# A wait for the landing of an earlier row gather ahead of each row gather on GpSimd

## The chip, the cores and the metric

The kernel runs on the 8 cores of one Trainium2 chip, each with its own part of the result. The metric is the device time in microseconds (us) of the slowest core. Engines are TensorE (PE in the profile), VectorE (DVE), ScalarE (ACT), GpSimd (POOL) and SyncE (SP). A core has 16 DMA engines, which carry all its transfers.

## The reference

One layer of a hybrid decoder: four causal token mixers with gates and an output projection, and after them a PEER feed-forward part, for 256 tokens of width 1024. Each token picks, per head, 16 of 16384 experts; an expert is one row of u_tab and one row of v_tab. The part that this case is about:

```
def peer_ffn(x, wq, sub_keys, u_tab, v_tab):
    def chunk(xc):
        q = (xc @ wq).reshape(PEER_TCHUNK, PEER_HEADS, 2, PEER_QDIM // 2)
        s = jnp.einsum('thpd,hpnd->thpn', q, sub_keys)
        v1, i1 = lax.top_k(s[:, :, 0], PEER_TOPK)
        v2, i2 = lax.top_k(s[:, :, 1], PEER_TOPK)
        ...
        g = jax.nn.softmax(vals, axis=-1)
        act = gelu(jnp.einsum('td,thkd->thk', xc, u_tab[e]))
        return jnp.einsum('thk,thkd->td', g * act, v_tab[e])
```

All tensors are float32. 32 tokens on each core, 8 heads and 16 picks make 4096 rows of u_tab and 4096 of v_tab per core, 4 KB each.

## The kernel before

Each core computes 32 tokens. Until about 165 us it streams 54 MB of weights through a ring of slots in SBUF and computes the mixers, the output projection and the queries of the feed-forward part; VectorE then finds the top 16 of each head. It holds the picks as an array of 128 partitions (a token and a quarter of the heads) by PICKS = 32 columns, 16 for each of two halves of the heads.

From the first picks on, GpSimd gathers rows. One gather is one indirect DMA: for one column of picks, each of the 128 partitions fetches its own row of 1024 floats, so 512 KB. The gathers are numbered n = 0 to 63: 0 to 31 fetch from u_tab, 32 to 63 from v_tab. They go into ROWS = 28 slots in turn: 12 in an area named `mixers` in the profile, 16 in the weights' `ring`. Every slot has its semaphore, `rows_loaded[n % ROWS]`, and each gather adds 16 to it, one from each DMA engine when its share (8 partitions) has landed. A reader of gather n waits until the semaphore has reached 16 * (n // ROWS + 1), so for the slowest of the 16 engines.

GpSimd's loop (L1216 to L1234) issues the gathers in order. It waits for the picks at n = 0, 8, 16 and 24, for the end of the weights' use before the first slot of the ring (n = 12), and from n = 28 on for the reader of the row that was in the slot before.

The readers are VectorE at L1165, one dot product of 128 x 1024 for each of the 32 u rows; then, after a gelu on ScalarE, VectorE at L1177 and L1178, which multiplies and adds 15 of the v rows (the even picks 0 to 28), and TensorE at L645, which adds the other 17 by four pairs of matmuls each (x8 in the profile): picks 1, 3, ... 29, then VectorE's sum (L641), then picks 30 and 31. So TensorE's v rows are gathers 33, 35, ... 61, then 62 and 63. VectorE adds the residual (L1180) and SP stores 128 x 256 floats.

Of the kernel before, what the change touches and what calls it, by code (L numbers as in the profile page):

```python
# [34 lines left out]
PK = 16  # L35
NK = 128
PICKS = 2 * PK
DVE_ROWS = list(range(0, PICKS - 2, 2))
PE_ROWS = [i for i in range(PICKS) if i not in DVE_ROWS]
EPS = 1e-6  # L40
# [7 lines left out]
ROWS = 12 + WROWS  # L48
# [52 lines left out]
def bcast(ap, n):  # L101

    return ap.unsqueeze(ap.ndim).to_broadcast([*ap.shape, n])


def repeat(ap, n, axis=1):

    shape = [*ap.shape]
    shape.insert(axis, n)
    return ap.unsqueeze(axis).to_broadcast(shape)  # L110


def build(nc, x_in, consts_in, rows_in, level_in, params_in, units_in, keys_in, u_tab, v_tab, out):
# [3 lines left out]
    with ExitStack() as ctx:  # L117
        def sem(name):
            return ctx.enter_context(nc.semaphore(name))
# [15 lines left out]
        def tile(name, *dims, dt=F32):  # L135
            n = 1
            for d in dims:
                n *= d
            t = mixers.take(n)
            if dt != F32:  # L140
                t = t.bitcast(dt)
            if len(dims) == 1:
                return t
            names = " ".join(f"d{i}" for i in range(len(dims)))
            return t.rearrange(f"p ({names}) -> p {names}", **{f"d{i}": d for i, d in enumerate(dims)})
# [83 lines left out]
        def rows(n):  # L229

            s = n % ROWS - (ROWS - WROWS)
            return ring[:, s * D:(s + 1) * D] if s >= 0 else rowring[:, n % ROWS, :]
# [12 lines left out]
        eq = tile("eq", 2 * 8 * PK)  # L245
        picked = tile("picked", 2, PICKS)
        e_f, e_u = tile("e_f", PICKS), tile("e_u", PICKS, dt=U32)
        gz = tile("gz", 2)
        dots, amp = tile("dots", PICKS), tile("amp", PICKS)
        prod, acc, row_w = tile("prod", D), tile("acc", D), tile("row_w", PICKS, NQ)  # L250

# [6 lines left out]
        rows_loaded = [sem(f"rows_loaded{i}") for i in range(ROWS)]  # L258
# [15 lines left out]
        def taken_by(name):  # L274

            if name in GROUP_AT:
                g = GROUP_AT[name]
                return proj_taken[g % PROJ_BANKS], g // PROJ_BANKS + 1
            j = JOB_AT[name]
            return job_taken[j % JOB_BANKS], j // JOB_BANKS + 1  # L280
# [16 lines left out]
        @block.sync  # L297
        def _(sp):
            key_units = [FIRST_UNIT[f"wq{half}"] + UNITS_OF[f"wq{half}"] - 1 for half in range(2)]
            n = KD * T // XPARTS  # L300
            for i in range(XPARTS):
                part = slice(KD + i * n if i else 0, KD + (i + 1) * n)
                sp.dma_start(xin[:, part], x_in[:, part]).then_inc(x_loaded[i], 16)
            for n in range(N_UNITS):
                if n >= WSLOTS:
                    sp.wait_ge(proj_full, n - WSLOTS + 1)
                z = UNIT_FLOATS.get(n, 2048)
                sp.dma_start(wslot(n)[:, 0:z], units_in[n][:, 0:z]).then_inc(w_loaded[n % WSLOTS], 16)
                if n == FIRST_UNIT["small"]:
                    sp.dma_start(csb, consts_in).then_inc(consts_loaded, 16)  # L310
                    sp.dma_start(rsb, rows_in).then_inc(rows4_loaded, 16)
                    sp.dma_start(level, level_in).then_inc(level_loaded, 16)
                    sp.dma_start(psb, params_in).then_inc(params_loaded, 16)
                if n in key_units:
                    sp.wait_ge(*taken_by(f"up{RET}"))
                    part = slice(8 * key_units.index(n), 8 * key_units.index(n) + 8)
                    sp.dma_start(keys[:, part, :], keys_in[:, part, :]).then_inc(keys_loaded[key_units.index(n)], 16)
            sp.wait_ge(S["y_ready"], 1)
            sp.dma_start(out, y_sb).then_inc(S["stored"], 16)
            sp.wait_ge(S["stored"], 16)  # L320

        @block.tensor
        def _(pe):
# [310 lines left out]
            for i in PE_ROWS:  # L634
# [3 lines left out]
                if i == PE_ROWS[-2]:  # L638
                    pe.wait_ge(S["rows_summed"], len(DVE_ROWS))
                    for j in range(QUARTERS):  # L640
# [167 lines left out]
        def _(dve):  # L808
# [359 lines left out]
            for half in range(2):  # L1168
# [4 lines left out]
                     S["weights_ready"])  # L1173
                for i in [i for i in DVE_ROWS if i // PK == half]:
                    n, a = PICKS + i, amp[:, i:i + 1]
# [6 lines left out]
        @block.gpsimd  # L1182
        def _(pool):
            g = nc.gpsimd
            fills = [(mean_w, 1.0 / (NQ * D)), (ones, 1.0), (reset, 1.0), (h_ex[:, :, 0:1], 0.0),
                     (h_kp[:, :, 0:NQ], 0.0), (vcs, 0.0), (pTc, 0.0), (of_group[:, 0:1], 0.0),
                     (of_group[:, 1:2], 1.0), (vm[:, :, :, HD:HD + 1], 1.0)]
            for i, (t, value) in enumerate(fills):
                g.memset(t, value).then_inc(pool_done, 1)
            pool.wait_ge(pool_done, len(fills))  # L1190
            g.memset(of_group[0:CMPG, 0:1], 1.0).then_inc(pool_done, 1)
            g.memset(of_group[0:CMPG, 1:2], 0.0).then_inc(pool_done, 1)
            pool.wait_ge(pool_done, len(fills) + 2)
            g.memset(reset[:, NQ:NQ + 1], 0.0).then_inc(filled, 1)

            for i in range(XPARTS):
                pool.wait_ge(x_loaded[i], 16)
            g.tensor_copy(xown, x.rearrange("p (k t) -> p k t", k=KD)[:, :, 0:NQ]).then_inc(S["xown_ready"], 1)

            pool.wait_ge(consts_loaded, 16)  # L1200
            by_quarter = lambda t: t.rearrange("p (j t) -> p j t", j=QUARTERS)
            g.tensor_tensor(by_quarter(ident), bcast(const("quarter"), NQ), repeat(const("query"), QUARTERS), ALU.mult
                            ).then_inc(S["masks_ready"], 1)
            g.tensor_copy(by_quarter(same), repeat(const("query"), QUARTERS)).then_inc(S["masks_ready"], 1)
            pool.wait_ge(S["masks_ready"], 2)

            pool.wait_ge(*taken_by("kcvc"))
            pool.wait_ge(params_loaded, 16)
            for half in range(2):
                g.tensor_tensor(kcp[half].rearrange("p g (n l) -> p (g n) l", l=CMPS),  # L1210
                                fmc.rearrange("p g (n l) -> p (g n) l", l=CMPS),
                                repeat(par("pe")[:, half * CMPS:(half + 1) * CMPS], 2 * CMPG), ALU.add
                                ).then_inc(S["kc_placed"], 1)
                pool.wait_ge(S["kc_placed"], half + 1)

            for n in range(2 * PICKS):  # L1216
                if n % 8 == 0 and n < PICKS:
                    pool.wait_ge(S["picks_ready"], n // 8 + 1)
                if n == ROWS - WROWS:
                    pool.wait_ge(proj_full, N_UNITS)  # L1220
                if n >= ROWS:
                    before = n - ROWS
                    if before < PICKS:
                        pool.wait_ge(S["rows_dotted"], before + 1)
                    else:
                        i = before - PICKS
                        if i in DVE_ROWS:
                            pool.wait_ge(S["rows_summed"], DVE_ROWS.index(i) + 1)
                        else:
                            pool.wait_ge(S["rows_added"], PE_ROWS.index(i) + 1)  # L1230
                i = n % PICKS
                g.indirect_dma_start(rows(n), None, u_tab if n < PICKS else v_tab,  # L1232
                                     bass.IndirectOffsetOnAxis(ap=e_u[:, i:i + 1], axis=0)
                                     ).then_inc(rows_loaded[n % ROWS], 16)  # L1234
# [140 lines left out]
```

## Time and profile before

| | us |
|---|---|
| median of 3 runs | 284.25 |
| lowest, highest | 284.04, 285.42 |
| the profiled execution | 283.89 |
| its span on the slowest core (core 0) | 282.0 |
| spans of the 8 cores | 275.6 to 282.0 |
| gathers, first issue to last on core 0 | 167.78 to 255.72 |

The span goes from the first to the last instruction of a core. Times in the rows are us from the start of their own core's span. A DMA share of 1.00 means that all 16 DMA engines of the core were busy in that stretch. GB/s is what they moved. Over the whole program the page gives TensorE 59% busy, VectorE 50%, GpSimd 26%, and its line of DMA shares stands at 9 tenths or more in nearly every slice up to the last two.

### The profile page before, as it was taken

Reading aid. Unit: us, or ns where it says so; the run is one execution under the profiler, and the core shown is the slowest. Engines: PE = TensorE matmul, PEld = TensorE weight load, DVE = VectorE, ACT = ScalarE, POOL = GpSimd, SP = SyncE. Lnnn points to the kernel's source line nnn. Section 1 sums busy time; section 2 is a strip of 40 time slices with the busy share of each in tenths; the row PEclk is TensorE's granted clock in tenths of the full one; section 3 lists DMA queues with packets and bytes.
Section 4 is the critical chain, followed back from the end, with each engine's and each line's share of the span. In section 5 each row is a group of like instructions: output and inputs, shape, how many; then the busy total and the mean of one; then the engine's idle time right before and its main releaser. Section 6 shows DMA issues by size and latency. Waiting matters only on the chain.

```text
span 282.0 us, 4149 instructions; the slowest of 8 cores (275.6 to 282.0 us)
## 1 busy us (share of the span) xinstructions
PE 167.5 (59%) x1619; PEld 114.9 (41%) x1619; DVE 142.3 (50%) x375; ACT 60.9 (22%) x112; POOL 72.5 (26%) x86
## 2 busy tenths in 40 slices
PE   2599987949999999999988882000000000064434
PEld 0188756728886886777845451000000000031101
DVE  2171558998411200011151087742289979879732
ACT  4304694085011333251010123000000100000000
POOL 2000000000002000000000017777587787773000
PEclk9999999976888888888888886555555555559557
DMA  5999999999999999999879988999999999999961
GB/s 153 302 309 351 331 340 340 350 328 337 351 336 337 340 332 344 337 330 342 318 242 299 321 358 245 297 309 340 329 350 318 334 334 331 331 334 323 338 236 37
DMA packets 17787, 88.24 MB, mean 313 GB/s; under 512 B 1988, under 2 KB 2404, under 8 KB 11496
## 3 DMA queue, kind: packets, MB, share of 16 engines
q1 hardware_dynamic: 8552, 54.42, 57.3%
q0 software_dynamic: 9216, 33.56, 36.0%
q8 instruction: 13, 0.21, 0.4%
q14 instruction: 6, 0.05, 0.1%
HBM read 87.83 MB, written 0.13 MB: 312 GB/s over the span
## 4 chain that ended last, share of the span: by engine, by line
PE 41%; DVE 19%; DMA 17%; issue 16%; ACT 3%; another core or an unknown queue 2%; POOL 1%; SPq 0%; DVEq 0%; ACTq 0%
PE ps L354 16%; PE ps L347 9%; DMA mixers<-in_v_tab,mixers 8%; PE ps L385 8%; DMA ring<-in_units 6%; DVE mixers L1165 3%; DMA xin<-in_x 3%; DVE mixers L927 2%; PE ps L532 2%; PE ps L424 2%; DVE mixers L1105 1%; PE ps L645 1%; PE ps L401 1%; DVE mixers L1104 1%
## 5 line engine op out<-in xcount | busy, mean ns | idle before, releaser
L645 PE MATMUL ps<-mixers 128*32 128x256 f32 x72 | 8.4, 608 | 82.9 <-DVE mixers L1172 76.9
L354 PE MATMUL ps<-ring,xin 128*128 128x256 f32 x192 | 51.8, 438 | 0.9 <-DMA ring<-in_units 0.9
L354 PEld LDWEIGHTS ps<-ring,xin 128*128 128x128 f32 x192 | 42.4, 223 | 8.5 <-issue 1.1
L1232 POOL DMA_INDIRECT mixers<-in_u_tab,mixers x16 | 17.0, 1063 | 88.0 <-DVE mixers L1122 81.6
L645 PEld LDWEIGHTS ps<-mixers 128*32 128x32 f32 x72 | 2.8, 157 | 88.1 <-issue 78.6
L385 PE MATMUL ps<-ring,xin 128*32 128x256 f32 (+2 forms) x384 | 22.8, 392 | 1.1 <-DMA ring<-in_units 1.1
L674 ACT ACTIVATE mixers<-ps 128x256 f32<-128x256 f32 (+8 forms) x30 | 12.0, 401 | 48.2 <-PE ps L354 21.1
L1165 DVE CUSTOM_DVE_ANT_0 mixers<-mixers 128x1024 f32<-128x1024 f32 x16 | 19.6, 1225 | 4.4 <-DVE mixers L1165 2.8
L1165 DVE CUSTOM_DVE_ANT_0 mixers<-ring,mixers 128x1024 f32<-128x1024 f32 x16 | 19.6, 1225 | 2.7 <-DVE mixers L1165 2.2
L385 PE MATMUL ps<-ring,mixers 128*32 128x256 f32 x256 | 18.2, 438 | 2.0 <-DMA ring<-in_units 1.4
L1232 POOL DMA_INDIRECT mixers<-in_v_tab,mixers x16 | 17.9, 1120 | 5.3 <-issue 4.3
L1232 POOL DMA_INDIRECT ring<-in_v_tab,mixers x16 | 17.5, 1096 | 4.9 <-issue 4.3
L1210 POOL TENSOR_TENSOR mixers<-mixers,psb 128x512 f32<-128x512 f32 x2 | 2.2, 1088 | 62.0 <-ACT mixers L674 61.9
L1232 POOL DMA_INDIRECT ring<-in_u_tab,mixers x16 | 15.0, 940 | 4.9 <-issue 4.9
L385 PEld LDWEIGHTS ps<-ring,xin 128*32 128x32 f32 x384 | 12.2, 116 | 9.8 <-DMA ring<-in_units 1.8
L347 PE MATMUL ps<-xin,ring 128*128 128x256 f32 x64 | 15.9, 411 | 0.0
L347 PEld LDWEIGHTS ps<-xin,ring 128*128 128x128 f32 x64 | 13.0, 206 | 2.4 <-issue 0.4
L385 PEld LDWEIGHTS ps<-ring,mixers 128*32 128x32 f32 x256 | 8.9, 122 | 8.8 <-DMA ring<-in_units 1.9
L645 PE MATMUL ps<-ring,mixers 128*32 128x256 f32 x64 | 7.9, 516 | 7.3 <-DMA ring<-in_v_tab,mixers 3.7
L424 PE MATMUL ps<-ident,mixers 128*128 128x128 f32 (+4 forms) x30 | 6.7, 316 | 7.5 <-DVE mixers L957 4.2
L1178 DVE SCALAR_TENSOR_TENSOR mixers<-mixers 128x1024 f32<-128x1024 f32 x6 | 7.7, 1285 | 6.2 <-DMA mixers<-in_v_tab,mixers 5.5
L1178 DVE SCALAR_TENSOR_TENSOR mixers<-ring,mixers 128x1024 f32<-128x1024 f32 x8 | 10.3, 1285 | 1.0 <-DMA ring<-in_v_tab,mixers 0.7
(258 smaller groups left out, 220.8 us busy)
## 6 DMA issues: line engine op xcount, KB each, us to landing
ring<-in_units SPq DMA_DIRECT2D x45, 1024.0 KB, 16.8
ring<-in_units SPq DMA_DIRECT2D x4, 1036.0 KB, 24.7
mixers<-in_keys SPq DMA_DIRECT2D x2, 512.0 KB, 13.8
xin<-in_x SPq DMA_DIRECT2D x3, 256.0 KB, 4.9
csb<-in_consts SPq DMA_DIRECT2D x1, 316.0 KB, 15.1
xin<-in_x SPq DMA_DIRECT2D x1, 260.0 KB, 3.4
mixers<-in_u_tab,mixers POOLq DMA_INDIRECT x16
ring<-in_u_tab,mixers POOLq DMA_INDIRECT x16
```

The lines of the kernel that those rows point to most:

```text
L347: last = mm(o[:, i * T:(i + 1) * T], w[:, k, i * P:(i + 1) * P], tokens[:, k, :], start=(k == 0), stop=(k == KD - 1))
L354: last = mm(o[:, a * 256:(a + 1) * 256], xn[:, k, a * P:(a + 1) * P], w[:, k, :], start=(k == 0), stop=(k == KD - 1))
L385: last = mm(o[j * NQ:(j + 1) * NQ, 0:c], queries(k), w[:, i, j * c:(j + 1) * c], start=(k == 0), stop=(k == n * rows_ - 1))
L401: last = mm(two[par_][:, c:c + NQ], k[r, f, a * P:(a + 1) * P], q[r, f, :], start=True, stop=True)
L424: last = tp(o[0:src.shape[1], c:c + n], src, ident[0:n, 0:n])
L532: last = mm(banks[w][c:c + 2 * CMPG, 0:HD], blocks_at[l // CMPS][r, :, :, l % CMPS], wcmp[r, l, :], start=(l == 0), stop=(l == CMPL - 1))
L645: last = mm(o[j * NQ:(j + 1) * NQ, 0:256], row_w[:, i, :], rows(n)[:, j * 256:(j + 1) * 256], start=(i == PE_ROWS[0]), stop=(i == PE_ROWS[ ...
L674: taken(fn(dst, bank(name) if src is None else src, ACT.Copy), name)
L927: done(stt(dst[:, g, 0:m], src[:, g, back:back + m], cw[:, 4 * f + 3 - back:4 * f + 4 - back], dst[:, g, 0:m], ALU.mult, ALU.add), S["conv ...
L1165: done(v.tensor_tensor_reduce(prod, rows(i), x2rep, 1.0, 0.0, ALU.mult, ALU.add, dots[:, i:i + 1]), S["rows_dotted"])
L1178: stt(acc, rows(n), a, acc, ALU.mult, ALU.add), S["rows_summed"])
L1232: g.indirect_dma_start(rows(n), None, u_tab if n < PICKS else v_tab, bass.IndirectOffsetOnAxis(ap=e_u[:, i:i + 1], axis=0)).then_inc(rows_ ...
```

## The change

Ahead of gather n, from n = 8 on, GpSimd also waits until gather n-8 has landed, on all 16 DMA engines. All other waits stay. The order of the instructions on every engine is what it was, and only this wait is new, on the 56 gathers from 8 to 63.

```diff
@@ -35,6 +35,7 @@
 PK = 16
 NK = 128
 PICKS = 2 * PK
+GATHER_LEAD = 8
 DVE_ROWS = list(range(0, PICKS - 2, 2))
@@ -1228,6 +1229,9 @@
                             pool.wait_ge(S["rows_summed"], DVE_ROWS.index(i) + 1)
                         else:
                             pool.wait_ge(S["rows_added"], PE_ROWS.index(i) + 1)
+                if n >= GATHER_LEAD:
+                    landed = n - GATHER_LEAD
+                    pool.wait_ge(rows_loaded[landed % ROWS], 16 * (landed // ROWS + 1))
                 i = n % PICKS
                 g.indirect_dma_start(rows(n), None, u_tab if n < PICKS else v_tab,
```

## Rows read from the trace of the kernel before

**Rows 1.** Spans and granted clocks of the cores, four of eight.
```profile
core 0: 282.0 us, clock 0.741
...
core 4: 281.5 us, clock 0.758
...
core 6: 281.1 us, clock 0.722
core 7: 280.6 us, clock 0.728
```

**Rows 2.** Chain that ended last, core 0, its end: start, us, what.
```profile
253.07 22.97 DMA mixers<-in_v_tab,mixers
...
276.09 1.08 PE ps L645 x8
```

**Rows 3.** The page: the gathers' queue (packets, MB, share), and the store's issue to landing.
```profile
q0 software_dynamic: 9216, 33.56, 36.0%
...
out<-mixers SPq DMA_DIRECT2D x1, 128.0 KB, 1.7
```

**Rows 4.** GpSimd's timeline (start, us, instruction, idle before): two on core 4, then two on core 0.
```profile
166.36 0.94 POOL L1232 DMA_INDIRECT mixers<-in_u_tab,mixers  x1 [0.31 <-issue]
...
247.61 0.94 POOL L1232 DMA_INDIRECT mixers<-in_v_tab,mixers  x1 [0.30 <-PE ps L645]
...
250.91 1.86 POOL L1232 DMA_INDIRECT mixers<-in_v_tab,mixers  x1 [0.73 <-DVE mixers L1177]
...
255.72 1.01 POOL L1232 DMA_INDIRECT mixers<-in_v_tab,mixers  x1 [0.30 <-issue]
```

**Rows 5.** TensorE's timeline: rows 43, 53, 61 on core 4; rows 53, 55, 61 on core 0.
```profile
246.40 1.08 PE L645 MATMUL ps<-ring,mixers 128*32 128x256 f32 x8 [1.91 <-DMA ring<-in_v_tab,mixers]
...
265.36 1.08 PE L645 MATMUL ps<-ring,mixers 128*32 128x256 f32 x8 [2.49 <-DMA ring<-in_v_tab,mixers]
...
275.40 1.08 PE L645 MATMUL ps<-mixers 128*32 128x256 f32 x8 [1.44 <-DMA mixers<-in_v_tab,mixers]
...
263.47 1.08 PE L645 MATMUL ps<-ring,mixers 128*32 128x256 f32 x8 [1.41 <-DMA ring<-in_v_tab,mixers]
266.85 1.08 PE L645 MATMUL ps<-ring,mixers 128*32 128x256 f32 x8 [2.30 <-DMA ring<-in_v_tab,mixers]
...
276.09 1.08 PE L645 MATMUL ps<-mixers 128*32 128x256 f32 x8 [1.41 <-DMA mixers<-in_v_tab,mixers]
```

**Rows 6.** Windows, core 0: engines' busy us, then PEclk, DMA share, GB/s.
```profile
168.00:190.00 22.00, 2.48 (x34) 1.09 (x34) 14.52 (x70) 2.75 (x5) 16.82 (x18) 0.57 0.90 273
...
270.00:278.00 8.00, 4.08 (x36) 1.39 (x40) 2.57 (x2) 0.00 (x0) 0.00 (x0) 0.50 0.36 146
...
270.00:272.00 2.00, 0.94 (x8) 0.20 (x8) 0.00 (x0) 0.00 (x0) 0.00 (x0) 0.50 0.73 299
...
276.00:278.00 2.00, 1.91 (x20) 0.99 (x24) 0.16 (x1) 0.00 (x0) 0.00 (x0) 0.50 0.11 35
```

**Rows 7.** Windows, core 4, the same columns.
```profile
246.00:265.00 19.00, 5.40 (x40) 1.03 (x40) 7.79 (x8) 0.00 (x0) 2.25 (x2) 0.50 0.97 330
265.00:278.00 13.00, 6.92 (x60) 1.90 (x64) 5.13 (x4) 0.00 (x0) 0.00 (x0) 0.50 0.32 129
...
260.00:262.00 2.00, 0.20 (x4) 0.20 (x8) 1.29 (x1) 0.00 (x0) 0.00 (x0) 0.50 0.99 330
...
264.00:266.00 2.00, 0.64 (x8) 0.20 (x8) 0.69 (x1) 0.00 (x0) 0.00 (x0) 0.50 0.80 317
266.00:268.00 2.00, 0.59 (x11) 0.15 (x8) 1.28 (x1) 0.00 (x0) 0.00 (x0) 0.50 0.51 207
```

**Rows 8.** Windows, core 7, one stretch.
```profile
270.00:272.00 2.00, 0.27 (x4) 0.20 (x8) 1.28 (x1) 0.00 (x0) 0.00 (x0) 0.50 0.91 371
```

**Rows 9.** Core 3: GpSimd's wait for indices, and its window of 190 to 195.
```profile
POOL ring L1232 <- DVE mixers L1122: 9.2, 1, 9.2
...
190.00:195.00 5.00, 0.00 (x0) 0.00 (x0) 4.49 (x22) 0.00 (x0) 2.91 (x4) 0.50 0.70 238
```

## The prediction

> **What bounds the kernel now.** I read the cores' spans first, then the chain that ended last, then GpSimd's issues beside the waits of TensorE on the rows, and last the DMA share near the end. The slowest cores are 0, 4, 6 and 7, within 1.4 us of each other [rows 1]; a change counts only if it helps all four. On core 0 the chain ends in one wait of 22.97 us for value rows out of v_tab, until 276.04, and then only TensorE, VectorE and the store are left [rows 2]. The profiled execution took 283.89 us, 1.9 us more than its span of 282.0, and lies 0.36 us under the median of 284.25. So the question is when the last gather lands on the last DMA engine.
>
> The gathers are 33.56 MB on q0 [rows 3], 64 of them, so 524 KB each. GpSimd issues one every 0.94 + 0.31 = 1.25 us at first [rows 4]; at 330 GB/s [rows 7] one lands every 524/330 = 1.59 us. So a backlog grows. On core 4 the last gather, number 63, is issued at 247.61 [rows 4], while TensorE, which needs a row from all 16 DMA engines, gets row 43 only at 246.40 [rows 5] (its last x8 group ahead of L641 is row 61, and each group before it is two rows earlier): GpSimd is 20 rows ahead of the slowest engine. How far is the average engine? What is left at 246 is 330 GB/s x 19 us + 129 x 13 = 7.95 MB, or 15.2 gathers [rows 7]; so the average engine has done 48.8 rows and the slowest 44. The engines are far apart, and this shows at the end: core 4's DMA share is 0.99 at 260, 0.80 at 264 and 0.51 at 266 [rows 7], but row 61 comes only at 275.40 and two more follow it at 1.25 us each [rows 5]. So 15 us, 263 to 278, pass between the first engine that runs dry and the last. On core 0 it is 8 us: a share of 0.73 from 270 on and 0.11 in the last stretch before 278 [rows 6]. The idle engine time in it is (1-0.36) x 8 = 5.1 us on core 0 and (1-0.32) x 13 = 8.8 us on core 4 [rows 6, 7].
>
> **The change, part by part.** It adds 56 waits on GpSimd and moves nothing. A wait that is already met costs next to nothing: the gaps between issues are 0.30 us now with the index and slot waits among them [rows 4]; I take 0 to 0.05 us each, hidden, since GpSimd is ahead of the DMA by far more. Nothing but later gathers is queued behind a waiting gather on GpSimd; SP's loads are on their own queue and are over by then. Who waits for the gathers: VectorE (L1165, L1178) and TensorE (L645).
>
> *When the wait binds.* Until 190 core 0 moved at most 273 x 22 = 6.0 MB, 11.5 gathers, and had issued 18 [rows 6]. The average engine is then 6.5 rows behind the issue, the slowest more, so the wait binds from about gather 16, near 187 us. From there GpSimd goes at the landings' 1.59 us, and gather 63 leaves when row 55 is complete: TensorE reads row 55 on core 0 at 266.85 [rows 5], against an issue at 255.72 now [rows 4].
>
> *Does a queue run dry?* The slowest engine always has 7 or 8 rows in its queue, 11 to 12 us at 1.59. From issue to landing on an empty engine I take 0.94 us of GpSimd [rows 4], 1.7 us (the store out<-mixers from issue to landing, the nearest row) [rows 3], and 1.25 us for the engine's own 8 packets, the pace of the end on core 4: rows 53 to 61 in 275.40-265.36 = 10.04 us, 1.255 each [rows 5]. That is 3.9 us. So only an engine that is more than 8 x 1.59 - 3.9 = 8.8 us ahead of the slowest waits for work; at the end's pace, 8 x 1.255 - 3.9 = 6.1 us. The change caps the spread at 6 to 9 us. The Trainium skill (DMA: Bandwidth & Descriptors, Rules for kernel authors) advises to issue a DMA early and wait late, since a fixed cost of about 2 us is then hidden; by that rule a wait before each issue is a loss, but with 7 rows still in flight that cost stays covered and the sum is the same.
>
> *What the cap is worth.* If the engines held back leave their share to the others, the end comes earlier by about half of what the spread loses. Core 4: from 15 to 7.5 us, the middle of the cap, 3.8 us. Core 0: from 8 to 7.5 us, 0.3 us; at the lower cap of 6 us, 1.0 us. Core 7 is full until 272 [rows 8], so 0. Cores 4 and 6 fall behind core 0 and 7, and the slowest core sets the time.
>
> *What it costs.* Held-back engines idle from about 187 to 265, not only at the end. Does the core's rate hold? At a DMA share of 0.99 core 4 moves 330 GB/s, at 0.80 still 317 [rows 7]: a fifth of the engines idle costs 4%, since each goes faster. The slowest engine had done 44 rows where the average had done 48.8, 10% less; if the fastest is as far on the other side, it idles 10% once it is held, and all 16 together 5% or less. 5% x 0.2 = 1% of the 78 us, 0.8 us at most on core 4; on core 0, with about half the spread, I take 0.3. The bounds are 0 and 0.8.
>
> *Covers.* VectorE's and TensorE's work on the value rows is hidden: from 263.47 on core 0 both only wait for rows [rows 5]. GpSimd now issues beside L1178; each gather beside VectorE's large operations lasts up to 1.86 us instead of 0.94 on core 0 [rows 4], which the 7 rows in flight cover; without that cover it would be 0.9 us once. The recycling of the 28 slots (a gather waits for its slot's reader) is met earlier than a lead of 8 asks.
>
> Sum on core 0: the gain is 0.3 to 1.0, of which I take 0.7, the cost 0.3: 282.0 - 0.7 + 0.3 = 281.6. Core 7 stays at 280.6, cores 4 and 6 end before it. That is 0.4 us less: 283.5 for the profiled execution, and with its 0.36 us to the median **283.8**.
>
> **The rivals.** *A. The freed share is worth more.* If even a small hold-back lets the slowest engine gain in the middle as it does at the end, the spread halves on every core and the partner cores gain too; core 0's 5.1 us of idle engine time goes down to 2.5. 284.25 - 2.5 = 281.7. For it: each engine moves 207/(16 x 0.51) = 25.4 GB/s when half are idle, 330/16 = 20.6 when all run [rows 7]. It may also relieve cores 1 to 3: GpSimd waits there 9.2 us for VectorE's indices, and core 3's DMA share drops to 0.70 [rows 9], but these cores are not the slowest. Against it: core 0's spread is already near the cap.
>
> *B. The slow engine is slow by itself.* Then holding the others back gives it nothing in the middle, and at the end it loses the empty machine that it has now: on core 4 the last 8 rows at 1.255 us become 1.58, core 0's pace of (276.09-263.47)/8 [rows 5], 2.6 us. Core 4 then ends at 281.5 + 2.6 = 284.1, and the time is 284.1 + 1.9 + 0.36 = 286.4. It decides as soon as core 4's slowest engine loses more than 0.5 us, since it ends that close to core 0, and it can be measured from 1.9 us on. For it: rows 43 to 53 took (265.36-246.40)/10 = 1.90 us each on core 4 [rows 5], a fifth over the average engine's 1.59. Against it: this engine does speed up once the others are done. The Trainium skill (DMA: Bandwidth & Descriptors, Latency and other measured facts) says that two of the sixteen, 7 and 15, are usually slower and suspects the rings that GpSimd's gathers use; by that rule B is the outcome. No row here names the engines.
>
> *C. The wait changes nothing*, because the rate belongs to the memory and the order of the engines evens out: 284.2. It falls in the same class as my forecast.
>
> **Numbers.** A measurement of this kernel can tell about 0.5%, 1.4 us, from no change. Forecast with C: 0.50 (0.35 and 0.15), nearly all of it within 0.5%; 0.01 goes to faster. A: 0.28, faster. B: 0.22, slower. So faster 0.29, same 0.49, slower 0.22. The range takes in A at 281.7 and B at 286.4, the larger bound of either cost and 0.1 us of room, and leaves about 0.1 on each side: 281.3 to 286.5.
>
> **What would show it.** GpSimd's timeline should have waits for DMA from about gather 16, an issue every 1.6 us, and the last issue at 262 to 267 on all cores. The DMA share should stay at 0.97 or more until about 268 on core 4 and fall within 6 to 9 us. B would show in rows 53 to 61 of core 4 at 1.5 us or more with a later end. Wrong would be a DMA share under 0.95 between 190 and 260 (starved engines), or a last landing on core 0 before 276.

## The result, and the profile after

| | before | after |
|---|---|---|
| median, us (20 runs each, on one chip) | 284.93 | 283.37 |
| lowest, highest | 283.39, 288.28 | 282.10, 285.27 |
| ratio, 95% interval | | 0.9957 [0.9939, 0.9975] |
| the profiled execution, its span | 283.89, 282.0 | 282.1, 280.2 |
| spans of the 8 cores | 275.6 to 282.0 | 277.4 to 280.2 |

The change is worth 0.43%, between 0.25% and 0.61%, or 1.2 us of 284.25. The medians are over all runs, while each ratio is taken from those runs alone in which no half of the chip was slower at a lower clock than the other, and where a profiled execution had such a half (e1 and e9 below), its rows are from the other one. That is inside "within 0.5%", where the forecast of 283.8 had 0.16%. All lines before GpSimd's loop have moved down by one, and L1232 is now L1236.

The cores' spans after, which answer to [rows 1]:

```profile
core 0: 279.3 us, clock 0.762
...
core 2: 280.2 us, clock 0.760
...
core 4: 278.3 us, clock 0.761
core 5: 280.0 us, clock 0.767
core 6: 279.8 us, clock 0.768
```

The three longest cores before (0, 4, 6) are all shorter. Cores 2 and 5 now come last: the cores lie 2.8 us apart where it was 6.4.

These two executions differ in one more thing, which the change can't have caused, since it adds no wait ahead of gather 8. The first gather left 1.2 us earlier in the mean of the cores (at 163.5 us, before at 164.7). From gather 0 to the last landing it took 111.0 us in the mean of the cores before and 111.6 after. On core 4 it fell from 114.2 to 112.1, on core 0 it stayed (110.8 and 110.7), on core 7 it rose from 109.4 to 113.1. So the gain is established by the 20 runs; this pair of traces shows a longest core that got shorter, and not a shorter mean core.

The chain that ended last, core 2, its end (start, us, what), against [rows 2]:

```profile
235.12 11.21 DMA ring<-in_v_tab,mixers
247.09 13.58 DMA ring<-in_v_tab,mixers
262.19 0.98 issue
263.17 10.67 DMA mixers<-in_v_tab,mixers
273.88 1.08 PE ps L646 x8
```

The chain still runs through value rows until row 61. But one step from a gather's issue to its landing on all engines is now 10.67 to 13.58 us, where it was 22.97: a row waits behind 7 others and not behind 14 to 20.

GpSimd's timeline on core 0 (start, us, instruction, idle before), against [rows 4]: gather 0, gathers 14 to 16, and the last, 63.

```profile
164.54 1.14 POOL L1236 DMA_INDIRECT mixers<-in_u_tab,mixers  x1 [80.66 <-DVE mixers L1123]
...
182.49 0.94 POOL L1236 DMA_INDIRECT ring<-in_u_tab,mixers  x1 [0.31 <-DMA mixers<-in_u_tab,mixers]
183.80 0.94 POOL L1236 DMA_INDIRECT ring<-in_u_tab,mixers  x1 [0.37 <-DMA mixers<-in_u_tab,mixers]
186.43 1.80 POOL L1236 DMA_INDIRECT ring<-in_u_tab,mixers  x1 [1.69 <-DMA mixers<-in_u_tab,mixers]
...
264.20 0.93 POOL L1236 DMA_INDIRECT mixers<-in_v_tab,mixers  x1 [0.30 <-issue]
```

On this core the first long wait for a landing is the 1.69 us ahead of gather 16, at 186.43. Other cores idle earlier, where 0.3 us is the least: core 2 0.4 and 0.9 us ahead of gathers 12 and 13, core 4 1.4 us ahead of 12, core 1 already 0.95 us ahead of gather 8. Ahead of gather 16 itself cores 4 to 7 wait 2.0 to 8.3 us for VectorE's picks and not for a landing. Gather 63 leaves at 264.20, 99.7 us after gather 0, where it was 87.9 us (167.78 to 255.72). On the eight cores it leaves between 261.3 and 266.5.

TensorE's timeline on core 4, rows 43, 53, 55 and 61, then rows 62 and 63 together, against [rows 5]:

```profile
240.73 0.79 PE L646 MATMUL ps<-ring,mixers 128*32 128x256 f32 x8 [0.27 <-issue]
...
258.56 1.08 PE L646 MATMUL ps<-ring,mixers 128*32 128x256 f32 x8 [2.79 <-DMA ring<-in_v_tab,mixers]
261.44 1.08 PE L646 MATMUL ps<-ring,mixers 128*32 128x256 f32 x8 [1.80 <-DMA ring<-in_v_tab,mixers]
...
272.24 1.08 PE L646 MATMUL ps<-mixers 128*32 128x256 f32 x8 [1.45 <-DMA mixers<-in_v_tab,mixers]
...
273.95 1.68 PE L646 MATMUL ps<-mixers 128*32 128x256 f32 x16
```

Row 43 is complete on all 16 engines by 240.73 at the latest (it was 246.40), row 53 at 258.56 (265.36), row 61 at 272.24 (275.40). So the slowest engine of core 4 is 5.7 to 6.8 us ahead of its old time in the middle. Of that 1.1 us is the earlier start of this core's gathers (162.55, before 163.67). The rest, 4.6 to 5.7 us, it gains although the core as a whole moves hardly more bytes by then: the rate is the same, and its share of it is larger. From row 53 to 61 it goes slower than before, 13.68/8 = 1.71 us a row against 1.255, since the other engines are not done any more and take their part. Of the 6.8 us gained by row 53, 3.2 are left at row 61, and 2.1 of them when the earlier start is taken off.

Windows after, core 4 (busy us of PE, PEld, DVE, ACT, POOL, then PEclk, DMA share, GB/s), against [rows 7]:

```profile
190.00:260.00 70.00, 10.70 (x88) 3.31 (x88) 58.52 (x96) 1.93 (x4) 48.89 (x43) 0.52 1.00 331
...
266.00:268.00 2.00, 1.08 (x8) 0.20 (x8) 0.05 (x1) 0.00 (x0) 0.00 (x0) 0.50 0.91 303
268.00:270.00 2.00, 0.29 (x4) 0.20 (x8) 1.23 (x1) 0.00 (x0) 0.00 (x0) 0.50 0.40 164
270.00:272.00 2.00, 0.79 (x8) 0.00 (x0) 0.95 (x1) 0.00 (x0) 0.00 (x0) 0.50 0.11 43
```

Core 0 has a share of 1.00 in 268 to 270 and 0.54, 0.21 and 0.06 in the three stretches of 2 us after it. On core 4 the share was 0.80 at 264 and still 0.08 at 276; now it falls from 0.91 at 266 to 0.11 at 270. In the middle the rate on this core is unchanged, 331 against 330 GB/s. Over the eight cores the rate in 190 to 260 is 317 to 331 GB/s (mean 323.5), where it was 316 to 333 (326.1): holding the leading engines back costs 0.8% of 70 us, 0.6 us.

The issues of gathers on core 4 (count, median us from issue to landing on all engines), before:

```profile
ring<-in_v_tab,mixers POOLq DMA_INDIRECT x16, 29.4
```

And after:

```profile
ring<-in_v_tab,mixers POOLq DMA_INDIRECT x16, 12.3
```

This line, the rate of a long window and the fall of the share at the end are what the experiments are read by.

### The profile page after: what moved, and what is told of

The parts are those of the page before. It is cut to its first block, busy times and chain, and to the rows that moved or that the text cites. A ratio compares the mean times of both kernels' runs of the same rounds, so it can differ in the third digit from the quotient of the medians.

```text
span 280.2 us, 4189 instructions; the slowest of 8 cores (277.4 to 280.2 us)
## 1 busy us (share of the span) xinstructions
PE 160.9 (57%) x1619; PEld 105.6 (38%) x1619; DVE 142.3 (51%) x375; ACT 60.9 (22%) x112; POOL 77.5 (28%) x86
## 4 chain that ended last, share of the span: by engine, by line
DMA 42%; PE 29%; issue 13%; DVE 12%; ACT 1%; POOL 1%; SPq 0%; ACTq 0%; DVEq 0%; POOLq 0%
DMA ring<-in_units 22%; PE ps L355 14%; DMA ring<-in_v_tab,mixers 9%; DMA mixers<-in_v_tab,mixers 8%; PE ps L348 5%; PE ps L386 3%; DMA xin<-in_x 3%; DVE mixers L1166 2%; PE ps L533 1%; DVE mixers L1106 1%; PE ps L646 1%; DVE mixers L1105 1%; PE ps L425 1%; PE ps L402 1%; PE ps L443 1%
## 5 line engine op out<-in xcount | busy, mean ns | idle before, releaser
L646 PE MATMUL ps<-mixers 128*32 128x256 f32 x72 | 9.5, 634 | 67.9 <-DMA mixers<-in_v_tab,mixers 67.9
L355 PE MATMUL ps<-ring,xin 128*128 128x256 f32 x192 | 46.7, 406 | 2.6 <-DMA ring<-in_units 2.4
L355 PEld LDWEIGHTS ps<-ring,xin 128*128 128x128 f32 x192 | 38.9, 205 | 8.9 <-issue 2.9
L1236 POOL DMA_INDIRECT mixers<-in_u_tab,mixers x16 | 17.1, 1067 | 88.1 <-DVE mixers L1123 82.7
L646 PEld LDWEIGHTS ps<-mixers 128*32 128x32 f32 x72 | 2.1, 146 | 74.5 <-issue 58.2
L386 PE MATMUL ps<-ring,mixers 128*32 128x256 f32 x256 | 19.8, 446 | 9.9 <-DMA ring<-in_units 9.1
L386 PE MATMUL ps<-ring,xin 128*32 128x256 f32 (+2 forms) x384 | 21.3, 364 | 2.4 <-DMA ring<-in_units 2.2
L1236 POOL DMA_INDIRECT mixers<-in_v_tab,mixers x16 | 18.9, 1179 | 8.3 <-issue 3.8
L1236 POOL DMA_INDIRECT ring<-in_u_tab,mixers x16 | 18.4, 1152 | 8.1 <-DMA ring<-in_u_tab,mixers 3.2
L1236 POOL DMA_INDIRECT ring<-in_v_tab,mixers x16 | 18.2, 1138 | 6.8 <-issue 4.2
L646 PE MATMUL ps<-ring,mixers 128*32 128x256 f32 x64 | 8.6, 634 | 18.9 <-DMA ring<-in_v_tab,mixers 18.9
L348 PE MATMUL ps<-xin,ring 128*128 128x256 f32 x64 | 14.3, 382 | 1.0 <-DMA ring<-in_units 1.0
L348 PEld LDWEIGHTS ps<-xin,ring 128*128 128x128 f32 x64 | 12.0, 190 | 3.0 <-issue 1.4
## 6 DMA issues: line engine op xcount, KB each, us to landing
mixers<-in_u_tab,mixers POOLq DMA_INDIRECT x16, 10.7
```

The costliest lines, as they stand in the source:

```text
L348: last = mm(o[:, i * T:(i + 1) * T], w[:, k, i * P:(i + 1) * P], tokens[:, k, :], start=(k == 0), stop=(k == KD - 1))
L355: last = mm(o[:, a * 256:(a + 1) * 256], xn[:, k, a * P:(a + 1) * P], w[:, k, :], start=(k == 0), stop=(k == KD - 1))
L386: last = mm(o[j * NQ:(j + 1) * NQ, 0:c], queries(k), w[:, i, j * c:(j + 1) * c], start=(k == 0), stop=(k == n * rows_ - 1))
L646: last = mm(o[j * NQ:(j + 1) * NQ, 0:256], row_w[:, i, :], rows(n)[:, j * 256:(j + 1) * 256], start=(i == PE_ROWS[0]), stop=(i == PE_ROWS[ ...
```

## The experiments

Twelve kernels ran. All are the kernel after with small edits, and each is compared with the kernel before, timed beside it on the same chip. That kernel had medians of 283.85, 283.77, 284.04 and 284.52 us on these four occasions.

**Theory S (spread).** The wait caps how far the 16 DMA engines can be apart. The end, when some are idle and one still works, gets shorter. With a lead too small, leading engines run dry and the rate falls. **Rival P (pace).** The wait makes GpSimd issue more slowly, and that alone relieves the core. **Rival B** of the prediction (a slow engine that only loses) would have shown as a slower kernel, and was already against the result.

### Leads of 4, 6 and 16

```diff
-GATHER_LEAD = 8
+GATHER_LEAD = 4      (e1)
+GATHER_LEAD = 6      (e2)
+GATHER_LEAD = 16     (e4)
```

> The lead is 4 rows instead of 8. Spread theory (the wait caps how far the fast DMA engines run ahead of the slowest, and the end comes earlier by about half of what the spread loses): a lead of 4 caps it at 4 x 1.59 - 3.9 = 2.5 us, so the DMA share falls from full to 0.1 within 3 us, against 5 to 6 us with a lead of 8 and 8 to 15 without; the time is 2.0 to 3.5 us below the kernel before. Pace rival (the gain comes from GpSimd issuing slower, which relieves VectorE, whatever the engines' spread): no further gain, 1 to 1.5 us below before, as with a lead of 8. Starvation (only 4 rows in flight do not cover 3.9 us on the fast engines): the DMA share between 190 and 260 falls under 0.95 and the time rises above before.

> The lead is 6 rows. Spread theory: cap 6 x 1.59 - 3.9 = 5.6 us, at the end's pace of 1.25 us 3.6 us; 1.5 to 2.5 us below the kernel before, between leads 8 and 4. Pace rival: as with 8, 1 to 1.5 us below. Starvation: not yet, DMA share stays at 0.98 or more.

> The lead is 16 rows. Spread theory: cap 16 x 1.59 - 3.9 = 21 us, above every spread seen without the wait, so the same as the kernel before within 0.5 us. Pace rival: the backlog of 20 rows is cut to 16, a small part of the gain, 0 to 0.5 us below; it hardly tells the two apart, but it shows whether the bare waits cost anything: more than 0.5 us above before would mean that they do.

| lead | median, us | ratio, 95% interval |
|---|---|---|
| 4 | 293.55 | 1.0298 [1.0246, 1.0350] |
| 6 | 281.97 | 0.9919 [0.9887, 0.9951] |
| 16 | 284.61 | 1.0002 [0.9970, 1.0034] |

Core 0's window with a lead of 4:

```profile
190.00:250.00 60.00, 5.77 (x44) 1.24 (x48) 43.91 (x68) 1.72 (x3) 38.98 (x32) 0.50 0.92 280
```

Core 4's windows with a lead of 6:

```profile
190.00:250.00 60.00, 8.65 (x64) 1.64 (x64) 47.18 (x70) 1.71 (x3) 42.90 (x37) 0.50 1.00 321
...
270.00:272.00 2.00, 0.81 (x8) 0.00 (x0) 0.97 (x1) 0.00 (x0) 0.00 (x0) 0.50 0.93 367
272.00:274.00 2.00, 1.72 (x19) 0.81 (x22) 0.32 (x1) 0.00 (x0) 0.00 (x0) 0.50 0.44 174
274.00:276.00 2.00, 1.92 (x20) 0.45 (x12) 0.00 (x0) 0.00 (x0) 0.00 (x0) 0.50 0.02 6
```

Core 4's with a lead of 16:

```profile
190.00:250.00 60.00, 6.65 (x52) 1.40 (x56) 44.81 (x67) 1.71 (x3) 43.91 (x43) 0.50 0.99 329
266.00:268.00 2.00, 0.98 (x8) 0.20 (x8) 0.12 (x1) 0.00 (x0) 0.00 (x0) 0.50 0.78 281
268.00:270.00 2.00, 0.13 (x8) 0.03 (x4) 1.26 (x1) 0.00 (x0) 0.00 (x0) 0.50 0.61 242
```

A lead of 16 hardly binds: the end fades slowly from 266 on (the last four gathers land on their engines over 10 us), as in the kernel before, and the time is that of before. A lead of 6 gives up 1 to 2% of the rate (321 GB/s in the mean of the cores from 190 to 250, and 319 in e11, for 325.5) and gets it back at the end, which falls from 0.93 to 0.02 in 4 us. A lead of 4 gives up 10% (280 to 298 GB/s on cores 0 to 3), and no short end pays for that. S as it was expected for a lead of 4, 2.0 to 3.5 us below before, failed; of the three expectations starvation came. At 6 the 2.3 us (0.81%) lie in S's 1.5 to 2.5 and not in P's 1 to 1.5, which the interval also reaches.

### Wait for the first engine alone

The plan was to wait for any first landing of gather n-8 (a count of one in place of 16), which would give the pace without the cap. It wasn't tried: such a wait is met while the other engines still write the slot, which leaves a race.

### Half of the rows

```diff
-                if n >= GATHER_LEAD:
+                if GATHER_LEAD <= n < PICKS:      (e5, lead 6)
+                if n >= PICKS:                    (e6, lead 6)
```

> Lead 6, but the wait stands only ahead of gathers 6 to 31 (u rows); the v rows, 32 to 63, are issued as in the kernel before. Spread theory: what counts is how far the DMA engines are apart when the last row lands; the spread is small at row 31 and grows again over 32 free rows to about 6 to 10 us, so half of the gain of lead 6 or less is left: 0 to 1.2 us below the kernel before. Pace rival (the gain is relief of VectorE's index work and of GpSimd's wait for it, all of it ahead of 205 us): the whole gain of lead 6 stays, 2.0 to 2.5 us below.

> Lead 6, but the wait stands only ahead of gathers 32 to 63 (v rows). Spread theory: the spread of 4 to 12 us at row 31 is taken back by the cap over the last 32 rows, so at the end the DMA share falls within 4 to 5 us as with lead 6; nearly the whole gain stays, 1.5 to 2.5 us below the kernel before. Pace rival: no relief in the index phase, so within 0.5 us of before.

The u rows alone gave 283.62 us, 0.9965 [0.9928, 1.0002]; the v rows alone 282.39 us, 0.9958 [0.9923, 0.9992]. Each is about half of the whole, 1.0 and 1.2 us, though neither is told apart from a lead of 6 on all rows. S had 0 to 1.2 us for the first, which came, and 1.5 to 2.5 for the second, which is more than what came. P had the whole gain for the first and none for the second; neither came. With the wait on the u rows alone the spread grows again, from some 3 us at row 31 to 4 to 8 us at row 63. With the wait on the v rows alone it is 3.1 us in the last four gathers, but the switch to it has a price where the engines are already far apart. Core 6, where row 24 took 12 us from its first engine to its last:

```profile
205.00:210.00 5.00, 0.00 (x0) 0.00 (x0) 4.86 (x9) 0.50 (x2) 0.00 (x0) 0.50 1.00 336
210.00:215.00 5.00, 0.00 (x0) 0.00 (x0) 3.19 (x7) 0.00 (x0) 0.00 (x0) 0.50 0.96 317
215.00:220.00 5.00, 0.00 (x0) 0.00 (x0) 4.03 (x7) 0.00 (x0) 0.21 (x1) 0.50 0.55 205
220.00:225.00 5.00, 0.00 (x0) 0.00 (x0) 4.86 (x9) 0.00 (x0) 4.09 (x4) 0.50 0.53 147
```

For nearly 15 us GpSimd issues nothing (0.00 us busy, then 0.21), and for 10 us half of the DMA time is idle, until the slowest engine has come up. So the cap shortens the end, but switched on late it first costs idle time. The u rows alone are not told from no gain by their interval; if the gain is real, a cap early leaves less to grow later.

### Leads of 5 and 7, and lead 6 again

> The lead is 5 rows, between 4 (2.98% slower than before, DMA share 0.88 to 0.95) and 6 (0.8% faster). From issue to the first engine's landing a gather took about 5 us in the run with lead 4, which 4 rows of 1.59 us cover by only 1.4 us. Spread theory with that starvation: 5 rows, 7.95 us, leave 3 us for the unevenness, about the spread itself: DMA share 0.96 to 0.99, and a time between 1 us below and 2 us above the kernel before. If the cap alone counted, it would be 2.5 us or more below.

> Lead 7 in place of 8 or 6. Theory (spread cap against starved engines, with 1.0023 at a lead of 5, 0.9919 at 6 and 0.9957 at 8): between its neighbours, 0.991 to 0.996, with the end falling within 4 to 5 us. If 6 was a lucky point, 7 gives 0.996 to 0.999.

> Lead 6 once more, on this chip beside lead 7: 0.989 to 0.995 if the first measurement (0.9919) holds.

A lead of 5 took 284.61 us, 1.0023 [0.9992, 1.0054]; 7 took 282.27 us, 0.9937 [0.9905, 0.9969]; 6 again 282.43 us, 0.9943 [0.9909, 0.9977]. Core 4's windows with a lead of 5:

```profile
190.00:250.00 60.00, 7.56 (x56) 1.44 (x56) 43.38 (x66) 1.71 (x3) 39.68 (x35) 0.50 0.98 306
...
274.00:276.00 2.00, 1.63 (x16) 0.60 (x16) 0.42 (x1) 0.00 (x0) 0.00 (x0) 0.50 0.92 320
276.00:278.00 2.00, 1.83 (x20) 0.39 (x16) 0.00 (x0) 0.00 (x0) 0.00 (x0) 0.59 0.13 47
```

The end falls from 0.92 to 0.13 within 2 us, where a lead of 6 took 4 us. But the rate in the middle is 306 GB/s at a DMA share of 0.98, and 307 in the mean of the cores: 6% is missing and the share hardly shows it.

The landing times of the gathers on each engine say why. The trace has, for about two thirds of these gathers, the time at which all 16 engines reported. The three columns after the lead are means over those of gathers 52 to 59 that are complete in the trace (40 to 48 of 64, with a lead of 4 19 of 32); without a limit and with 16 they lie mostly on cores 4 to 7. The next column has gathers 60 to 63, complete on nearly every core. The rate is from 190 to 250, the mean over the cores; the row for a lead of 4 is from cores 0 to 3.

| lead | issue to first engine, us | issue to all, us | spread, us | spread of 60 to 63, us | GB/s | ratio |
|---|---|---|---|---|---|---|
| none | 16.7 | 28.3 | 11.6 | 9.7 | 325.5 | 1 |
| 16 | 14.4 | 25.1 | 10.8 | 10.1 | 325.1 | 1.0002 |
| 8 | 5.8 | 12.3 | 6.5 | 5.7 | 323.0 | 0.9957 |
| 7 | 6.0 | 10.7 | 4.7 | 4.2 | 324.1 | 0.9937 |
| 6 | 5.8 | 9.2 | 3.4 | 2.4 | 321.0 | 0.9919 |
| 5 | 5.4 | 7.7 | 2.3 | 2.1 | 307.3 | 1.0023 |
| 4 | 4.9 | 6.5 | 1.5 | 1.4 | 291.5 | 1.0298 |

From 8 down to 5 the time to the first engine stays at 5.4 to 6.0 us, whatever the lead: this is what a gather takes from issue to landing on the leading engine at full load. The time to all engines is the lead times about 1.54 us, as the wait itself makes it: a gather can't leave before the one a lead ahead of it has landed. So the spread is the lead times 1.54 us less 5.7 us: 6.6, 5.1, 3.5 and 2.0 us for leads of 8, 7, 6 and 5, against 6.5, 4.7, 3.4 and 2.3 measured. Without a limit the spread at the end differs by core, from 5.5 us on core 3 to 15.4 on core 4, 9.7 in the mean. A lead takes off what is above the cap, and at a cap of 2 us the rate has fallen by 6%.

What the shorter spread is worth is less clear than the spread itself. From gather 0 to the last landing the traces have, in the mean of the cores, 111.0 us without a limit, 111.5 at 16, 111.6 at 8, 109.8 at 7, 109.0 and 111.2 at 6, and 114.0 at 5: two traces of one kernel differ by 2 us. The spans of the timed runs are firmer, and they show two parts. With a lead of 6 the mean span of the cores is 1.5 us shorter (0.9 us the second time), and the time, which goes by the slowest core, comes 0.7 and 0.6 us closer to that mean. With a lead of 5 the mean core is 1.7 us longer, but the time only 0.9 us. So a part of the gain is that the cores end closer together. Why they do was not tested.

### A weights' stream that waits as well

```diff
-GATHER_LEAD = 8
+GATHER_LEAD = 6
...
+                if n >= 5:
+                    sp.wait_ge(w_loaded[(n - 5) % WSLOTS], 16 * ((n - 5) // WSLOTS + 1))
```

> Lead 6 on all gathers, and the same wait on the weights: SyncE waits until weight load n-5 has landed before it issues weight load n (1 MB each, 3.1 us at 330 GB/s; now up to 10 are in flight). Spread theory extended to the weights: TensorE's last weights come when the slowest engine has them, and the first gather is issued 1 to 2 us earlier than with lead 6 alone; time 1 to 2 us below that of lead 6, about 3.5 us below the kernel before. Against it: the first rows' own cap evens the engines anyway, and what the weights' loads lose in one place is made up in the other: the time of lead 6, 2 to 2.5 us below before. Starvation of the loads (DMA share under 0.97 between 30 and 150 us) would show as later first gathers.

281.53 us, 0.9931 [0.9901, 0.9961], the lowest median of all, but no different from a lead of 6 alone. The cap on the weights' loads shows no gain.

### The pace without the wait

```diff
+        pace = alone("pace", 256)
+        paced = sem("paced")
...
-                    landed = n - GATHER_LEAD
-                    pool.wait_ge(rows_loaded[landed % ROWS], 16 * (landed // ROWS + 1))
+                    g.memset(pace, 0.0).then_inc(paced, 1)
+                    pool.wait_ge(paced, n - GATHER_LEAD + 1)
```

GATHER_LEAD is 14 in e9 and 36 in e13, and here it is only the first gather that is slowed.

> No gather waits for a landing. From gather 14 on GpSimd instead fills 128x256 floats of a scratch tile with zeros and waits for that, which makes one issue last about 1.25 + 0.35 = 1.6 us, the landings' pace: the last gather is still issued some 10 to 15 us later than in the kernel before, but nothing holds a fast DMA engine back for a slow one. Theory (what helps is the wait for all 16 engines, which caps how far they spread): the spread at the end stays 8 to 15 us and the ratio lies at 0.998 to 1.005. Rival (what helps is the slower pace of issue: GpSimd, VectorE and the queue are less in each other's way): 0.990 to 0.996, as with the waits.

It took 297.31 us, 1.0463 [1.0388, 1.0537], and missed both expectations. GpSimd's timeline on core 4 tells why:

```profile
184.89 0.95 POOL L1238 DMA_INDIRECT ring<-in_u_tab,mixers  x1 [0.27 <-POOL pace L1235]
185.83 0.33 POOL L1235 MEMSET pace<- 128x256 f32 x1
186.43 0.95 POOL L1238 DMA_INDIRECT ring<-in_u_tab,mixers  x1 [0.27 <-POOL pace L1235]
...
187.97 1.89 POOL L1238 DMA_INDIRECT ring<-in_u_tab,mixers  x1 [0.27 <-POOL pace L1235]
...
190.47 1.94 POOL L1238 DMA_INDIRECT ring<-in_u_tab,mixers  x1 [0.27 <-POOL pace L1235]
...
193.00 1.94 POOL L1238 DMA_INDIRECT ring<-in_u_tab,mixers  x1 [0.27 <-POOL pace L1235]
```

Until 187 an issue comes every 1.54 us, as meant. Then VectorE's dot products run one after the other, and each gather's issue lasts 1.94 us: one every 2.53 us. Core 4 moved 217 GB/s at a share of 0.74 from 210 to 230: its engines had too little to do. So e9 says nothing on S against P. It shows the dearness of an issue beside VectorE (more below), and it gives the time of a gather on nearly empty engines: 3.2 us to the first engine, 5.2 to all (gathers 52 to 59, cores 4 to 7).

> The fill of a scratch tile between gathers again, with no wait for a landing, but only from gather 36 on, where GpSimd is already some 10 rows ahead, so that no queue runs dry: an issue every 1.55 to 1.6 us where VectorE is quiet, and the last issue some 8 to 12 us later than in the kernel before (near 258 to 265), the pace that the wait gives, without its cap on the spread of the engines. Theory (the cap is what helps): the spread at the end stays over 8 us and the ratio is 0.998 to 1.003. Rival (the slower pace is what helps): ratio 0.992 to 0.996 with the spread as it may be. If the spread itself falls to 6 us without any wait, the two can't be told apart this way.

285.82 us, 1.0025 [0.9977, 1.0072]. Gather 63 leaves 102.1 us after gather 0 in the mean of the cores, against 100.7 with the change and 87.5 in the kernel before. But the mean hides two groups: it is 107.2 to 108.1 us on cores 0 to 3 and 95.2 to 97.7 on cores 4 to 7. Core 4:

```profile
190.00:250.00 60.00, 6.26 (x48) 1.24 (x48) 47.24 (x72) 1.71 (x3) 49.59 (x54) 0.50 1.00 332
...
272.00:274.00 2.00, 1.08 (x8) 0.20 (x8) 0.19 (x1) 0.00 (x0) 0.00 (x0) 0.50 0.69 258
274.00:276.00 2.00, 0.34 (x4) 0.20 (x8) 1.28 (x1) 0.00 (x0) 0.00 (x0) 0.50 0.31 125
276.00:278.00 2.00, 0.74 (x8) 0.00 (x0) 1.00 (x1) 0.00 (x0) 0.00 (x0) 0.50 0.20 80
278.00:280.00 2.00, 1.79 (x20) 0.87 (x24) 0.29 (x1) 0.00 (x0) 0.00 (x0) 0.50 0.19 68
```

On cores 4 to 7 a part of the later issue is there, with the full rate (326 to 332 GB/s), and the end fades: on core 4 from 0.69 to 0.19 over 8 us, and gathers 52 to 59 are 8.8 us apart on these cores. Cores 0 to 3 are no test of P: they moved 304 to 318 GB/s from 190 to 250, core 0 only 261 from 250 to 260, so they ran short of gathers, and without any wait for a landing their engines came to within 1.2 to 1.8 us of each other. The expectation had named this case as one in which S and P can't be told apart.

So the ratio, with no gain, mixes a cost of dry queues on half of the cores with whatever the pace is worth on the rest. In this trace cores 4 to 7 took 108.1 to 109.6 us from gather 0 to the last landing, less than their 109.4 to 114.2 before, although their engines stayed apart; that may be the pace, or that four other cores asked for less. P is not excluded by this run. What speaks for S is the row of leads and the two halves; that the pace has no part in the gain is not shown.

### Eight for the u rows, six for the v rows

```diff
-                if n >= GATHER_LEAD:
-                    landed = n - GATHER_LEAD
+                lead = GATHER_LEAD if n < PICKS else 6
+                if n >= lead:
+                    landed = n - lead
```

> Lead 8 for the u rows and 6 for the v rows. Theory: the spread at the end is capped by the last lead, so the end is that of lead 6 (4 us), and the middle costs no starved engine: 0.991 to 0.995, no better than lead 6 by more than 0.001. If the tighter lead already starves engines in the u rows at lead 6, this one is faster than lead 6 by 0.002 or more.

283.39 us, 0.9964 [0.9927, 1.0000], above the expected 0.991 to 0.995 and no better than 6 or 7 throughout. A lead of 6 with two measurements (0.9919, 0.9943) and 7 with one (0.9937) are the best simple versions, at about 0.993; none of them is told from 8 by its interval.

## Why the prediction was right, and where it was off

- **The bound.** The last landing on the slowest engine: right. The chain after ends there as before, and over the leads the time falls with the spread until the rate falls too.
- **When the wait binds.** Gather 16 near 187 was said. On core 0 the first long wait is at gather 16, 186.43; short ones begin at gathers 12 and 13, and on core 1 at gather 8. The last issue was said for 262 to 267; it was 261.3 to 266.5.
- **The cap on the spread** was put at 6 to 9 us, with 7.5 taken. It measured 6.5 in gathers 52 to 59. The step behind it was mis-sized: issue to landing was worked out as 3.9 us on an empty engine, of which 1.7 came from the store, alone on an idle core. At full load the first engine needs 5.8 us. 8 x 1.59 - 5.8 = 6.9 is what the same sum gives. On nearly empty engines (e9) it was 3.2 to 5.2 us, so 3.9 was a fair price, but for another situation.
- **What it is worth.** Here a step failed: that the end comes earlier by half of what the spread loses, core by core. It gave 3.8 us on core 4 and 0.3 to 1.0 on core 0, of which 0.7 was taken. Core 4's span fell by 3.2 us and core 0's by 2.7, but that is partly where their gathers start. Counted from gather 0 to the last landing core 4 gained 2.1 us, while the spread of its last four gathers fell from 15.4 to about 7.1 us: a quarter, not a half. Core 0 gained 0.1 us, while its spread fell from 9.3 to 5.5. The mean core gained nothing in this pair of traces. With leads of 6 the mean core gained 0.9 to 1.5 us over many runs, for a spread that fell by about 7 us. What gave the rest of the measured 1.2 us at a lead of 8 is open; that the cores end closer together had no term in the sum.
- **What it costs.** 0.3 us was taken, between 0 and 0.8. The mean rate of the cores from 190 to 260 fell by 0.8%, 0.6 us. Right in size, a little low; and at the same time no engine was seen idle (a share of 0.98 or more on every core), where 5% had been reckoned.
- **The sum.** 0.45 us of gain was forecast, 1.2 us (0.7 to 1.7) measured. The range held; the forecast had less than half of the gain, and since the term for core 0 is not what the traces show, that it came out close is in part luck. The prediction also took core 7 as unmoved at 280.6 and so as a floor at 1.4 us of gain; it came to 279.0.
- **Rival A** (the freed share is worth more, 281.7) had one thing right: the slowest engine gains in the middle and not only at the end, 4.6 us at row 43 on core 4 without the earlier start. But at a lead of 8 the time went only half of the way. At a lead of 6 it went nearly all of it: 0.9919 and 0.9943 of 284.25 are 281.9 and 282.6 us.
- **Rival B** (286.4) failed. It had the rows right: the last 8 rows of core 4's slowest engine slowed to 1.71 us, even more than the 1.58 that it named. It missed that this engine was by then 6.8 us ahead of its old time, 5.7 without the earlier start. The Trainium skill (DMA: Bandwidth & Descriptors, Latency and other measured facts) has two of the sixteen engines as usually slower; no run here names the engines, but the slowest one caught up when the others were held.
- **The advice against waits.** The Trainium skill (DMA: Bandwidth & Descriptors, Rules for kernel authors) says to issue early and wait late. Here it holds below a lead of 6: at 5 the gain is gone (1.0023), at 4 the time is 1.0298. Above that, issuing still earlier (16 or no limit) gave nothing and let the engines drift apart.
- **The signs.** The share stayed at 0.96 or more in every 10 us from 190 to 260, except for 0.78 and 0.94 on core 5 from 190 to 200, where GpSimd waited 8.3 us for VectorE's indices. Core 4's share fell between 266 and 272, within the 6 to 9 us given, but 1 to 2 us sooner than the 268 that was named. Rows 53 to 61 at 1.5 us or more was named as the sign of B together with a later end; the pace came and the end was earlier. A last landing on core 0 before 276 was named as a sign of error: it came at 275.3, row 61 was taken at 272.88 (it was 276.09). This sign fired, and it was a poor one: where a core's gathers start shifts by 3 us from one execution to the next.
- **A reading that didn't hold.** That cores 1 to 3 wait 8 to 9 us for indices [rows 9] looked like a property of these cores. In the trace after, cores 5 and 7 wait (8.3 and 5.0 us) and core 3 doesn't. It moves from run to run.

## What to carry to other kernels

Where one queue feeds many DMA engines and a reader needs all of them, a deep queue lets the engines drift apart, and the last transfer waits for the one behind: look at how slowly the DMA share falls at the end. Bound the number of transfers in flight, so that the lead times the time of one transfer is the loaded issue-to-landing time plus a few microseconds; here 6 to 7 transfers of 512 KB, and one fewer than 6 already costs the whole gain. A small gain of this kind has to be read from many runs: where a core's work starts shifts by more than the gain from one execution to the next. Read starvation from GB/s and not from the DMA share, and bound the depth from the first transfer on, since a limit that comes late must first wait for the slowest engine.

## What the runs showed of the hardware that was not expected

**The DMA share hides starvation.** With a lead of 5 core 4 moved 306 GB/s at a share of 0.98, where it moved 330 at 0.99 without a limit; all eight cores show shares of 0.97 to 0.99 at 301 to 314 GB/s. At the end it goes the other way: a core at full share moves more. Core 1 with a lead of 6:

```profile
268.00:270.00 2.00, 0.99 (x8) 0.20 (x8) 0.03 (x1) 0.00 (x0) 0.00 (x0) 0.50 0.98 383
270.00:272.00 2.00, 0.56 (x12) 0.24 (x12) 1.29 (x1) 0.00 (x0) 0.00 (x0) 0.50 1.02 420
```

In the same stretch of their own spans cores 0 and 2 stood at shares of 0.07 and 0.20, so this is most likely what their being done leaves to core 1. A share near 1 went with anything from 301 to 420 GB/s.

**A gather's issue beside VectorE's dot products took 0.96 us in one phase and 1.94 us in another.** In the kernel before, core 4, GpSimd and VectorE run in step for many rows:

```profile
194.78 0.96 POOL L1232 DMA_INDIRECT ring<-in_u_tab,mixers  x1 [0.30 <-issue]
196.05 0.96 POOL L1232 DMA_INDIRECT ring<-in_u_tab,mixers  x1 [0.30 <-issue]
```

VectorE's, in the same stretch:

```profile
194.97 1.22 DVE L1165 CUSTOM_DVE_ANT_0 mixers<-mixers 128x1024 f32<-128x1024 f32 x1
196.12 0.08 DVE L1165 DVE_READ_ACCUMULATOR2_ANT mixers<- 128x1 f32 x1
196.24 1.22 DVE L1165 CUSTOM_DVE_ANT_0 mixers<-mixers 128x1024 f32<-128x1024 f32 x1
```

Both have a period of 1.27 us, and each gather begins 0.19 us ahead of a dot product. In e9 a gather could be issued 1.54 us after the last at the earliest; it then began 0.1 to 0.15 us after the start of a dot product, lasted 1.94 us, and the period became 2.53 us, two dot products. An addition of 0.3 us to a loop on GpSimd so doubled its period. The Trainium skill (SBUF — State Buffer, two separate sides) describes a port pair of VectorE and GpSimd that is locked for a whole instruction; a step from one dot product to two is what such a lock would give, though no run here isolates the port. In the kernel after an issue can last long too (1.80 us at gather 16 on core 0), but there rows are still in flight meanwhile.
